# Opening a fused two-block transformer kernel: the second half of the residual turned in 32x32 blocks by VectorE and 16 transfers instead of by TensorE

### What does this kernel compute?

```python
h = rmsnorm(x, norm_mix_g[l])          # x: (1, 256, 2048)
proj = h @ w_in[l]                     # w_in: 2048 x 4096
u = proj[..., :POOL_WIDTH]
qkv = proj[..., POOL_WIDTH:].reshape(B, S, 3, N_HEADS, HEAD_DIM)
```

### Which lines change?

The 16 TensorE transposes of the residual's second half, which stood before step 2, are taken out. VectorE transposes that half in 32x32 blocks, in iteration 1, after the low part of step 2's weights. SyncE issues the 16 transfers after the load of step 5. ScalarE and VectorE split the eight tiles at the same places as before, but from the moved blocks. The counts of turned tiles and of rounds are adapted, and the squares of the residual go to another scratch buffer, since the usual one overlaps the blocks' buffers.

```diff
-        ROUNDS = (["aq", "ak", (H_MLP, 0), ...
+        ROUNDS = ([(H_IN, 1), "aq", "ak", (H_MLP, 0), ...
...
-        RT_AFTER = {"mm1": "mm0", ...
+        RT_AFTER = {"aq": (H_IN, 1), "mm1": "mm0", ...
...
-        RS_AFTER = {"ak": "aq", (H_MLP, 1): (H_MLP, 0), ...
+        RS_AFTER = {"ak": "aq", (H_MLP, 0): (H_IN, 1), (H_MLP, 1): (H_MLP, 0), ...
...
-        TURNED = {H_IN: 0, H_OUT: 8, H_OUT2: 16}
+        TURNED = {H_IN: 0, H_OUT: 4, H_OUT2: 12}
...                                              # SyncE
+                    elif (n, k) == (0, 5):
+                        move_by_sp(sp, (H_IN, 1))
...                                              # TensorE, during_wq_in
-                elif (k, j) == (2, 0):
-                    pe.wait_ge(x_landed[0], 32)
-                    pe.wait_ge(ht_lo, KT * H_IN + KT // 2)
-                    turn8(residual, 1, 1)
...                                              # ScalarE
                     elif (n, k) == (0, 2):
-                        split_turned(H_IN, lambda k: G_IN + k, 1, 1)
+                        split_blocks(H_IN, G_IN, 1)
                     elif (n, k) == (0, 3):
...
-                        squares_of(X, N_IN)
+                        squares_of(X, N_IN, F1_JUNK)
...                                              # VectorE
+                    elif (n, k) == (0, 1):
+                        dve.wait_ge(x_landed[0], 32)
+                        for t in range(TT):
+                            dve.transpose(RT[:, t, :].rearrange("p (g m r) -> p g m r", g=P // SIDE, r=SIDE),
+                                          X[:, t, COLS:D].rearrange("p (m g r) -> p g m r", g=P // SIDE, r=SIDE)).then_inc(blocks_turned, 1)
                     elif (n, k) == (0, 2):
-                        split_turned(H_IN, lambda k: G_IN + k, 1, 1)
+                        split_blocks(H_IN, G_IN, 1)
```

More of the change, by code:

```diff
@@ L452, in build @@
         M_ROUNDS = [("m", q) for q in range(16)]
-        ROUNDS = (["aq", "ak", (H_MLP, 0), (H_MLP, 1)] + M_ROUNDS[:8] + [(H_IN2, 0), (H_IN2, 1), "cq", "ck", "bq", "cv", "bv", "mm0", "mm1", "gl", "xk0", "xk1",
+        ROUNDS = ([(H_IN, 1), "aq", "ak", (H_MLP, 0), (H_MLP, 1)] + M_ROUNDS[:8] + [(H_IN2, 0), (H_IN2, 1), "cq", "ck", "bq", "cv", "bv", "mm0", "mm1", "gl", "xk0", "xk1",
                   (H_XQ, 0), (H_XQ, 1), (H_MLP2, 0), (H_MLP2, 1)] + M_ROUNDS[8:])
@@ L459, in build @@
                   "bv": (RT_BV, RS_BV), "mm0": (RT_M, RS_M[0]), "mm1": (RT_M, RS_M[1]), "gl": (RT_7, RS_U), "xk0": (RT_XQ, RS_XQ), "xk1": (RT_7, RS_U), (H_XQ, 0): (RT_XQ, RS_XQ), (H_XQ, 1): (RT_XQ, RS_XQ)}
-        RT_AFTER = {"mm1": "mm0", "ak": "aq", (H_MLP, 0): "ak", (H_MLP, 1): (H_MLP, 0), ("m", 0): (H_MLP, 1), (H_IN2, 1): (H_IN2, 0), "cq": ("m", 7),
+        RT_AFTER = {"aq": (H_IN, 1), "mm1": "mm0", "ak": "aq", (H_MLP, 0): "ak", (H_MLP, 1): (H_MLP, 0), ("m", 0): (H_MLP, 1), (H_IN2, 1): (H_IN2, 0), "cq": ("m", 7),
                     "ck": "cq", "cv": "ck", "bv": "cv", "xk1": "gl", (H_XQ, 0): "xk0", (H_XQ, 1): (H_XQ, 0), (H_MLP2, 0): "bv", (H_MLP2, 1): (H_MLP2, 0),
                     ("m", 8): (H_MLP2, 1)}
-        RS_AFTER = {"ak": "aq", (H_MLP, 1): (H_MLP, 0), ("m", 0): (H_MLP, 1), (H_IN2, 1): (H_IN2, 0), "cq": ("m", 7), "ck": "cq", "bq": "ck",
+        RS_AFTER = {"ak": "aq", (H_MLP, 0): (H_IN, 1), (H_MLP, 1): (H_MLP, 0), ("m", 0): (H_MLP, 1), (H_IN2, 1): (H_IN2, 0), "cq": ("m", 7), "ck": "cq", "bq": "ck",
                     "cv": "bq", "xk1": "gl", (H_XQ, 0): "xk0", (H_XQ, 1): (H_XQ, 0), (H_MLP2, 0): "cv", (H_MLP2, 1): (H_MLP2, 0), ("m", 8): (H_MLP2, 1)}
```

### Where does the old version spend its time?

One profiled execution on the slowest core, in us unless ns is written; L12 is line 12 of the kernel. 1 busy time (PEld: TensorE's weight loads), 2 busy tenths in 40 slices (PEclk: granted clock), 3 DMA queues, 4 the chain that ended last, 5 costly groups with the idle time before them and its releaser, 6 DMA issues.

```text
span 2496.7 us, 28360 instructions
## 1 busy us (share of the span) xinstructions
PE 2484.4 (100%) x11921; PEld 2060.5 (83%) x11921; DVE 1489.8 (60%) x1271; ACT 1072.9 (43%) x875; POOL 113.9 (5%) x195
## 2 busy tenths in 40 slices
PE   9999999999999999999999999999999999999998
PEld 7888888888888888888878888888888888888887
DVE  5465655544455545778779996644655644456544
ACT  5444443333334334555455544543443433334333
POOL 0000000000000000121110002000000000000000
PEclk9999999999999999999999999999999999999999
DMA  8654676666566756687664457744766656566653
GB/s 302 210 186 137 208 230 206 212 208 199 188 217 221 230 190 213 204 293 215 204 202 151 162 188 238 230 139 147 221 216 213 221 192 196 191 206 232 225 196 135
DMA packets 162174, 510.26 MB, mean 204 GB/s; under 512 B 16656, under 2 KB 45472, under 8 KB 161024
## 3 DMA queue, kind: packets, MB, share of 16 engines
q1 hardware_dynamic: 154976, 486.40, 59.8%
q0 software_dynamic: 6656, 21.52, 2.8%
q10 hardware_dynamic: 416, 0.52, 0.1%
HBM read 466.43 MB, written 4.20 MB: 189 GB/s over the span
## 4 chain that ended last, share of the span: by engine, by line
PE 98%; DVE 1%; ACT 1%; issue 0%; DMA 0%; POOLq 0%; SPq 0%; POOL 0%; ACTq 0%
PE ps L853 31%; PE ps L854 30%; PE ps L857 30%; PE ps L1310 1%; PE ps L1293 1%; DVE weights_lo L1854 0%; DVE conv_out L2135 0%; PE ps L984 0%; PE ps L823 0%; PE ps L1082 0%; PE ps L1055 0%; ACT weights_hi L1369 0%; PE ps L886 0%; PE ps L1227 0%; PE ps L875 0%; PE ps L879 0%
## 5 line engine op out<-in xcount | busy, mean ns | idle before, releaser
L1854 DVE TENSOR_TENSOR weights_lo<-weights_raw,weights_hi 128x2048 fp32r<-128x2048 f32 x431 | 986.8, 2290 | 882.3 <-ACT weights_hi L1369 882.3
L1369 ACT ACTIVATE weights_hi<-weights_raw 128x2048 fp32r<-128x2048 f32 x431 | 825.0, 1915 | 1157.3 <-PE ps L857 1099.5
L853 PE MATMUL ps<-weights_hi,stationary_hi 128*128 128x512 f32 x2408 | 943.8, 392 | 2.2 <-DVE weights_lo L1854 1.1
L854 PE MATMUL ps<-weights_lo,stationary_hi 128*128 128x512 f32 x2408 | 937.3, 389 | 0.0
L857 PE MATMUL ps<-weights_hi,stationary_lo 128*128 128x512 f32 x2408 | 741.6, 389 | 0.0
L853 PEld LDWEIGHTS ps<-weights_hi,stationary_hi 128*128 128x128 f32 x2408 | 452.0, 188 | 97.7 <-issue 3.5
L857 PEld LDWEIGHTS ps<-weights_hi,stationary_lo 128*128 128x128 f32 x2408 | 452.0, 188 | 94.5
L854 PEld LDWEIGHTS ps<-weights_lo,stationary_hi 128*128 128x128 f32 x2408 | 452.2, 188 | 92.4
L853 PE MATMUL ps<-weights_hi,hidden_hi 128*128 128x512 f32 x1008 | 392.1, 389 | 0.0
L854 PE MATMUL ps<-weights_lo,hidden_hi 128*128 128x512 f32 x1008 | 392.1, 389 | 0.0
L857 PE MATMUL ps<-weights_hi,hidden_lo 128*128 128x512 f32 x1008 | 310.2, 389 | 0.0
(11 more groups left out here) (351 smaller groups left out, 959.6 us busy)
## 6 DMA issues: line engine op xcount, KB each, us to landing
weights_raw<-in_w SPq DMA_DIRECT2D x128, 1024.0 KB, 5.5
weights_raw<-in_w_in SPq DMA_DIRECT2D x79, 1024.0 KB, 5.6
weights_raw<-in_w_up SPq DMA_DIRECT2D x64, 1024.0 KB, 5.0
weights_raw<-in_w_down SPq DMA_DIRECT2D x64, 1024.0 KB, 5.7
weights_raw<-in_w_out SPq DMA_DIRECT2D x32, 1024.0 KB, 5.7
hidden<-turned_blocks SPq DMA_DIRECT2D x328, 64.0 KB
weights_raw<-in_wk SPq DMA_DIRECT2D x16, 1024.0 KB, 5.6
weights_raw<-in_wv SPq DMA_DIRECT2D x16, 1024.0 KB, 5.5
```

The source lines that it names most:

```text
L853: pe.matmul(o, xh, WHI[:, slot, j, c * BANK:(c + 1) * BANK], start=first and j == 0, stop=False)
L854: pe.matmul(o, xh, WLO[:, low, j, c * BANK:(c + 1) * BANK], start=False, stop=False)
L1369: act.activation(WHI[:, s % NSPLIT], RAW[:, s % NRAW], ACT.Copy).then_inc(hi_ready, 1)
L1854: dve.tensor_tensor(WLO[:, s % NRAW], RAW[:, s % NRAW], WHI[:, s % NSPLIT].bitcast(F32), ALU.subtract).then_inc(lo_ready, 1)
```

### How long did it take before?

| | |
|---|---|
| Median of 3 runs | 2498.93 us (2498.92 to 2499.45) |
| The profiled execution's own time | 2498.51 us |
| Its span | 2496.7 us |
| TensorE busy (matmuls) | 2484.4 us, 100% of the span |
| VectorE busy | 1489.8 us, 60% |
| ScalarE busy | 1072.9 us, 43% |
| GpSimd busy | 113.9 us, 5% |
| Granted TensorE clock, mean | 0.999 |

### What was predicted before the run?

TensorE was taken to bound the kernel, without slack to hide a new stall. Step 4's delay of 9.25 us (the 1.75 saved included) plus 1.8 for the clock gave 11.05, hence 2510.0 us, range 2507.8 to 2514.0.

### What happened to the run time?

The kernel needs nearly the same time, 0.5% more.

| | before | after |
|---|---|---|
| Median | 2498.97 us (2498.92 to 2499.45, 4 runs) | 2511.14 us (2510.2 to 2514.1, 4 runs) |
| Profiled execution, own time | 2498.51 us | 2510.63 us |
| Its span | 2496.7 us | 2508.8 us |
| Granted TensorE clock, mean | 0.999 | 0.996 |

The ratio is 1.005, with a 95% interval of 1.0038 to 1.0062: the kernel became slower by 0.5%. The forecast was 2510.0, in a range of 2507.8 to 2514.0.

What follows compares the result with a forecast made beforehand.

Steps and rivals of the forecast that it cites:

- Transposes gone from the chain: Before step 3 on TensorE: removing 16 transposes lets it reach steps 3 and 4 1.75 us earlier, on the path.
- Blocks turned by VectorE: After step 2's low part: two 32x32 transposes take 2.36 us, from 21.52 to 23.88, and cost nothing.
- 16 issues of SyncE: In SyncE's queue behind step 5's load, from 23.95: issuing the round takes 10.8 us, ending at 34.75.
- Last issue's end to landing: After SyncE's last issue: 1.42 us until all blocks have landed, at 36.17; the upper end adds 2.5.
- ScalarE's tiles and rounding, VectorE's low part: Behind the landing, in order: eight tiles 3.20, rounding 1.92, subtraction 2.29; 7.44 us in all.
- Step 4 begins: On TensorE: at 43.65 in place of 34.4, 9.25 us later, after standing still for 11.0 us from 32.65.
- Clock's return, in step 4: TensorE's clock falls in the stall and coming back costs 1.8 us, between 0 and 2.6.
- Further waits, late loads: After step 4: step 5's weights are ready in time and late loads for steps 6 to 8 cost nothing.
- The bytes decide: Rival: the round lands like one 1 MB load, at 29.55; step 4 2.6 us later, 2501.5 without the clock; chance 4%.
- The clock doesn't fall: Rival: the clock stays up in the stall or comes back at once; 9.25 + 0.2, 2508.4 us; chance 12%.
- all hidden: Rival: blocks land by 25.2, so only the 1.75 us saved is left, 2497.2 us; chance 2%.
- slower queue: Rival: issuing takes 11.68 us, landing 3.9 behind it; 2513.4 us, or 2514.2 with the clock's upper end; chance 17%.

Runs made afterwards that it cites:

- e5: Kernel before without the 16 TensorE transposes of the residual's second half, nothing in their place (wrong columns computed): 2497.3 us, ratio 0.9993.
- e6: Changed kernel, weights of steps 4 and 5 prepared ahead of the moved tiles, GpSimd's table loads starting two steps later: 2505.6 us, ratio 1.0025.
- f5: Changed kernel, but TensorE again turns tiles 8 to 11, tiles 12 to 15 are split in iteration 4, tables start two steps later: 2498.4 us, ratio 0.9997.
- f4: Changed kernel, but TensorE again turns tiles 8 and 9; e6's order of work, squares behind step 6's rounding: 2498.6 us, ratio 0.9998.
- e1: Changed kernel with 22 extra matmuls into an unused PSUM bank before step 4, so TensorE multiplies while it waits: 2509.6 us, ratio 1.0044.
- e3: Changed kernel, but ScalarE and VectorE prepare the weights of steps 4 and 5 ahead of the eight moved tiles: 2512.5 us, ratio 1.0053.
- e4: Changed kernel with each of the 16 transfers cut into two of 32 KB, the same bytes in 32 issues: 2520.7 us, ratio 1.0087.
- e7: Changed kernel, GpSimd issuing half of the 16 transfers, SyncE holding step 6's weight load until GpSimd's half has landed: 2507.9 us, ratio 1.0036.
- f3: Changed kernel, transfers issued 8 by SyncE, 4 each by ScalarE and GpSimd; weight loads held, weights prepared early, squares and tables later: 2500.2 us, ratio 1.0007.

### Why was the prediction right, step by step?

| Step | predicted | profile after |
|---|---|---|
| Transposes gone from the chain | -1.75 us | gone; -1.5 in e5's medians |
| Blocks turned by VectorE | 21.52 to 23.88 | 21.73 to 24.02 |
| 16 issues of SyncE | 10.8 us | 10.51 |
| Last issue's end to landing | 1.42 | 35.97 - 34.55 = 1.42 |
| ScalarE's tiles and rounding, VectorE's low part | 7.44 | 43.4 - 35.97 = 7.4 |
| Step 4 begins | 43.65, 9.25 late | 43.53, 9.1 late |
| Clock's return, in step 4 | 1.8 | about 2.8, and 0.2 for restarting |
| Further waits, late loads | none | none |
| Sum | 11.05 | 12.1 |

**The mechanism.** Every link that the prediction named is on the chain, in that order. It came out this close because each link had rows of its own: the same round of 16 issues, the same landing, the same eight tiles, elsewhere in the kernel. That the queue agrees to tenths is in part luck: the same 16 issues took 10.84 us in e6, 11.13 in f5 and 11.22 in f4.

**The term that was mis-sized** is the clock's return. The prediction bounded it by 0 and 2.6 us from the opening and took 1.8, arguing that the opening's matmuls had gaps and step 4's don't. The half pace lasted from 43.53 to 49.4, 5.9 us, and cost 8.5 - 5.7 = 2.8 against e1: just above the upper bound. Two things were wrong with it. The bound counted the opening's half pace only to 6.44, the end of its last slow transposes, while the next row at full pace is at 9.16; so 5.2 us was the least that it could have been. And gaps or none don't set it: in every run with a long wait the matmuls behind it stand as close, and the half pace lasted 5.9 us in e3 and 6.1 in e6, but 3.5 in e4 and 3.1 in e7. The 1.8 would have fitted the last two. One opening could not tell; which of the two the other executions of the changed kernel had wasn't profiled. The Trainium skill ("TensorE: Matmul & The Clock Gate", "Terms") takes the penalty as the throttled time times one minus the ratio of the clocks. For the 5.9 us in which TensorE worked that is 2.9, an estimate, and the traces agree with 2.8; the lower clock was granted from 35.7 on, but while TensorE stood still it cost nothing.

**Small terms.** e1's step 4 still takes 5.7 us, not 5.44: the first matmul after a wait is on the chain with 0.47 in place of 0.23, which the prediction left out. And 0.2 of the 9.1 is there before the change's first new instruction: step 2's rounding began at 17.47 in this execution and at 17.27 in that of before.

**The rivals.** "The bytes decide" is refuted by e4 for one queue: twice the issues with the same bytes cost 9.5 us. With two or three queues the DMA engines were nearly full (e7, f3), and there the issuing alone no longer decides. "The clock doesn't fall" is refuted by the windows. No run had the faster queue that "all hidden" would have needed: even three queues and 30.04 for the last issue gave a landing at 34.1, 9 us after it would have been early enough. Of the slower queue there is nothing in the profiled execution, but it may be in the spread.

**What stays open.** The changed kernel's executions spread over 3.9 us (2510.2 to 2514.1), e1's over 2.8, f3's over 4.6, while e5, without moved blocks on the path, spreads over 0.7 and f4, where they have slack, over 1.0. That looks as if the spread went with having the transfers on the path, but it isn't shown: f5, with slack, spreads over 1.9, and the kernel before, without these transfers, over 2.5 in its 24 runs beside e5. Only one execution of each kernel was profiled. Nor is it shown why the last transfers land 4 us behind their issue when two or three queues issue together. And fewer, larger transfers, the counterpart of e4, weren't tried.

### What carries over to other kernels?

Before work is moved from a full engine to idle ones, write down the date at which its first result is used and add up the detour as a chain: here 2.4 + 10.5 + 1.4 + 7.4 us had to fit between 21.7 and 32.7 to save 1.75. Where transfers are small and one queue issues them, count issues, not bytes; where several do, look at the DMA engines' share as well. Look also at what stands behind the wait on each in-order engine, since it becomes part of the detour; a stall long enough to lower TensorE's clock costs 1.6 to 3 us on top (half of the 3.1 to 6.1 us at half pace seen here). When a step is moved earlier, ask which transfers it releases: rounding one step of weights early let the tables go, and that cost more than it saved.

### What did the runs show of the hardware?

- A transfer issued by SyncE costs 0.64 us of its queue whether it carries 64 KB (10.51 for 16) or 32 KB (20.58 for 32), and 0.79 where the tables' loads crowd it (e3, 12.63 for 16); ScalarE's queue took 2.95 for four of 64 KB.
- The granted clock fell before a wait of 5.4 us was over (e6: 1.00 in 36 to 38 us, 0.50 in 38 to 40). In f3 the wait was 2.7 us, up to 36.0, and the clock fell even so, when TensorE was at work again:

```profile
36.00:38.00 2.00, 2.00 (x6) 0.58 1.00 389
38.00:40.00 2.00, 2.00 (x7) 0.57 1.02 420
40.00:42.00 2.00, 2.00 (x10) 1.00 1.03 424
```

- There it came back after less than 4 us of work, where the changed kernel needed 5.9. The length of the wait before doesn't order them: 3.5 us of work after a wait of 20.8 us (e4), 3.1 after 8.6 (e7), 6.1 after 5.4 (e6), 5.9 after 14.0 (e3). The return isn't a fixed price. In e7 step 4 began at 42.07:

```profile
44.00:46.00 2.00, 2.00 (x8) 0.71 0.93 336
```

- Eight transfers issued by SyncE landed 3.9 us after their last issue in e7, beside eight of GpSimd's, which took 4.4; SyncE's 16 alone took 1.4. The Trainium skill ("DMA: Bandwidth & Descriptors", "Specifications") has about 1 us to the first byte for GpSimd's path and 0.6 for SyncE's; these landings are of whole rounds, and no run here shows it.
